# A scan on one core: A turned by full transposes, channel sums by a block-diagonal matrix, the first inverse by a permutation

### Which function is being tuned?

```python
def wkv_scan(state0, r, dec, k, v, kk, a, reverse):
    def step(S, inp):
        d_t, k_t, v_t, kk_t, a_t = inp[:5]
        sa = jnp.einsum("bhvk,bhk->bhv", S, -kk_t)
        S = (S * d_t[:, :, None, :] + sa[..., None] * (kk_t * a_t)[:, :, None, :]
             + v_t[..., None] * k_t[:, :, None, :])
        out = jnp.einsum("bhvk,bhk->bhv", S, inp[5]) if emit else None
        return S, out
    return lax.scan(step, state0, xs, reverse=reverse)

def rwkv_readout(o, r, v, k_sum, g, r_k, ln_g, ln_b, w_o):
    mean = jnp.mean(o, axis=-1, keepdims=True)
    var = jnp.mean(jnp.square(o - mean), axis=-1, keepdims=True)
    o = (o - mean) * lax.rsqrt(var + GN_EPS)
    o = o * ln_g + ln_b                                   # per head of 64
    bonus = jnp.sum(r * k_sum * r_k, axis=-1, keepdims=True) * v
    return ((o + bonus) * jax.nn.silu(g)) @ w_o
```

### What was edited?

Four things change in the scan. The tile that holds A and R keeps each of them contiguous, and A is turned in 6 transposes of 128x128 instead of 24 products of 64x64 with the identity. The sums over the 64 channels of a head take one product with a block-diagonal 128x128 matrix in place of two with 64x64. For the first level of the inverse, GpSimd masks the product that already stands in SBUF (`pair_blocks`), and TensorE multiplies it with a matrix that swaps neighbouring rows; VectorE reads the result with each pair of columns swapped and adds the identity. It replaces 24 products of 64x64, two masked evictions and two adds. The first inverse moves in TensorE's order from between `Q(3)` and `chain(p, 7)` to behind `Q(4)`, and `p_start` in VectorE's order to behind `next_state(w3, 10)`. ScalarE copies the turned A in eight pieces instead of two.

```diff
@@ -59,7 +59,7 @@
 
 CT, NCONST = {}, 0
 for _n, _w in (("ident", 128), ("ones", 128), ("ones64", 128),
-               ("gla_mask", 128), ("ident2", 64), ("centre", 64), ("ident4", 32), ("inv_mask", 7 * 64), ("wkv_mask", 2 * 128)):
+               ("gla_mask", 128), ("ident2", 64), ("centre", 128), ("ident4", 32), ("inv_mask", 6 * 64), ("swap", 128), ("wkv_mask", 2 * 128)):
     CT[_n] = (NCONST, _w)
     NCONST += _w
 
@@ -78,10 +78,10 @@
     put("gla_mask", (i // CH == j // CH) & (i <= j))
     s, t = i % 64, j % 64
     put("ident2", (s == t)[:, :64])
-    put("centre", ((s == t) - 1.0 / CH)[:, :64])
+    put("centre", (i == j) - (i // 64 == j // 64) / CH)
     put("ident4", (i % 32 == j)[:, :32])
     m = [((s // (2 * b) == t // (2 * b)) & (s // b != t // b))[:, :64] for b in (1, 2, 4, 8, 16, 32)]
-    m = [m[0] & (t < s)[:, :64], m[0] & (t > s)[:, :64], *m[1:]]
+    put("swap", i == (j ^ 1))
     put("inv_mask", np.concatenate(m, 1))
     w = []
     for strict, incl in ((s < t, s <= t), (s > t, s >= t)):
@@ -1785,7 +1785,7 @@
         NLV = 5
         NCHAIN = NSTEP - 2
         XX = take(8, HALFC, 2, 2, CH)
-        AR = [take(NSTEP, 2, CH) for _ in range(3)]
+        AR = [take(2, NSTEP, CH).rearrange("p x u t -> p u x t") for _ in range(3)]
         AW = [take(NSTEP, 2, CH) for _ in range(2)]
         PT = [take(NSTEP, CH) for _ in range(2)]
         PQ = [take(NSTEP, CH) for _ in range(2)]
...
@@ -1857,8 +1845,8 @@
         FILLS = (("WU", 2), ("WU", 3), ("WU", 0), ("WU", 1), ("P1", 0), ("P1", 1), ("BT", 0), ("BT", 1), ("MR", 2), ("MR", 3),
                  ("NP", 0), ("NP", 1), ("MR", 0), ("MR", 1), ("P2", 0), ("P2", 1), ("KT", 0), ("KT", 1), ("G", 0), ("G", 1), ("G", 2), ("G", 3), ("AV", 0),
                  ("AV", 1), ("P3", 0), ("P3", 1), ("VT", 0), ("VT", 1), ("KS", 0), ("KS", 1), ("G", 4), ("G", 5),
-                 ("A", 0), ("A", 1), ("RC", 0), ("RC", 1), ("BO", 0), ("BO", 1), ("P4", 0), ("P4", 1), ("AT", 0), ("AT", 1),
-                 ("RS", 0), ("RS", 1), ("P5", 0), ("P5", 1), ("PI", 0), ("PI", 1), ("O", 0), ("O", 1))
+                 ("RC", 0), ("RC", 1), ("BO", 0), ("BO", 1), ("P4", 0), ("P4", 1), ("AT", 0), ("AT", 1),
+                 ("A", 0), ("A", 1), ("RS", 0), ("RS", 1), ("P5", 0), ("P5", 1), ("PI", 0), ("PI", 1), ("O", 0), ("O", 1))
 
         def fill_unit(name, p):
 
@@ -1950,20 +1938,15 @@
             def p_turned(lv):
                 def job(w, e):
                     if lv == 0:
-                        pe.wait_ge(p_started, 2 * (w + 1))
+                        for a_half in range(2):
+                            pe.wait_ge(*read_at("A", w, a_half))
                     else:
                         pe.wait_ge(pq_ready, level(w, lv - 1, 1))
                     name = f"P{lv}" if lv else "PI"
                     turned(name, lambda w, j: PQ[w % 2][:, 2 * j:2 * j + 2, :].rearrange("p s t -> p (s t)"))(w, e)
                 return job
 
-            def a_turned(w, e):
-                room_for(pe, "AT", w, e)
-                o = bank3(fill_bank("AT", w, e))
-                for q in range(HALFC):
-                    for h in range(2):
-                        last = mm(o[HS[h], q, :], AR[w % 3][HS[h], HALFC * e + q, 0, :], idh(h))
-                last.then_inc(*done_inc("AT", w, e))
+            a_turned = turned("AT", lambda w, j: AR[w % 3][:, 2 * j:2 * j + 2, 0, :].rearrange("p s t -> p (s t)"))
 
             def channel_sums(name, weight, src):
 
@@ -1971,27 +1954,25 @@
                 def job(i, e):
                     room_for(pe, name, i, e)
                     o = PS[:, fill_bank(name, i, e) * 512:fill_bank(name, i, e) * 512 + HALFC * CH]
-                    for h in range(2):
-                        last = mm(o[HS[h]], weight(h), src(i)[HS[h], cols(e)])
-                    last.then_inc(*done_inc(name, i, e))
+                    mm(o, C(weight), src(i)[:, cols(e)]).then_inc(*done_inc(name, i, e))
                 return job
 
...
-                channel_sums("KS", onesh, lambda i: RS)(i, e)
+                channel_sums("KS", "ones64", lambda i: RS)(i, e)
 
...
-            def first_inverse(w):
-                for h in range(2):
-                    room_for(pe, "A", w, h)
-                o = [bank3(fill_bank("A", w, h)) for h in range(2)]
-                for j in range(HALFC):
-                    for par in range(2):
-                        for h in range(2):
-                            last = mm(o[h][HS[par], j, :], AR[w % 3][HS[h], 2 * j + par, 0, :], XX[HS[h], bk_plane(w), j, 0, par, :])
-                            if (j, par) == (HALFC - 1, 1):
-                                last.then_inc(*done_inc("A", w, h))
+            def first_inverse(w, e):
+                room_for(pe, "A", w, e)
+                pe.wait_ge(pairs_masked, w + 1)
+                first = fill_bank("A", w, e) * 512
+                mm(PS[:, first:first + HALFC * CH], C("swap"), PQ[w % 2][:, half(e), :].rearrange("p q t -> p (q t)")).then_inc(*done_inc("A", w, e))
 
...
@@ -2197,7 +2174,6 @@
                 at(products, "G", p, 2)
                 chain(p, 6)
                 Q(3)
-                at(first_inverse, "A", p)
                 chain(p, 7)
                 both(centred, "RC")
                 both(bonus_sums, "BO")
@@ -2207,6 +2183,7 @@
                 both(a_turned, "AT")
                 chain(p, 9)
                 Q(4)
+                both(first_inverse, "A")
                 both(square_sums, "RS")
                 chain(p, 10)
                 both(p_turned(5), "P5")
@@ -2312,21 +2289,19 @@
                     n = level(w, lv, h)
                     v.wait_ge(q_done, n)
                     if lv == 0:
-                        v.wait_ge(p_started, 2 * (w + 1))
+                        for e in range(2):
+                            v.wait_ge(*read_at("A", w, e))
                     else:
                         v.wait_ge(pq_ready, n - 2)
                     pq = PQ[w % 2][:, h::2, :]
                     vtt(pq, bank3(h), pq, ALU.add).then_inc(pq_ready, 1)
 
             def p_start(w):
-                for h in range(2):
-                    v.wait_ge(*done_at("A", w, h))
-                    vtt(PQ[w % 2][:, h::2, :], bank3(fill_bank("A", w, h)), first_mask(w % 2)).then_inc(*read_inc("A", w, h))
-
-            def p_diagonal(w):
-                for h in range(2):
-                    v.wait_ge(*read_at("A", w, h))
-                    vtt(PQ[w % 2][:, h::2, :], PQ[w % 2][:, h::2, :], identb, ALU.add).then_inc(p_started, 1)
+                ones = C("ident2").rearrange("p (o t u) -> p o t u", o=1, u=2).broadcast_to([P, HALFC, CH // 2, 2])
+                for e in range(2):
+                    v.wait_ge(*done_at("A", w, e))
+                    o = bank3(fill_bank("A", w, e)).rearrange("p q (t u) -> p q t u", u=2)[:, :, :, ::-1]
+                    vtt(PQ[w % 2][:, half(e), :].rearrange("p q (t u) -> p q t u", u=2), o, ones, ALU.add).then_inc(*read_inc("A", w, e))
 
             def normal_out(i):
                 v.wait_ge(rt_ready, i + 1)
@@ -2385,12 +2360,8 @@
                     next_state(w3, 6)
                 if two:
                     inverse_update(w2, 3)
-                if one:
-                    p_start(w1)
                 if three:
                     next_state(w3, 7)
-                if one:
-                    p_diagonal(w1)
                 if one and w1 % 2 == 1:
                     for e in range(2):
                         bonus_values(w1 // 2, e)
@@ -2404,6 +2375,8 @@
                     inverse_update(w2, 4)
                 if three:
                     next_state(w3, 10)
+                if one:
+                    p_start(w1)
                 if wc < NUNIT:
                     cumulate(wc)
                 if fill_unit("RC", p - 1) is not None:
@@ -2438,7 +2411,12 @@
 
             def a_turned(w, e):
                 a.wait_ge(*done_at("AT", w, e))
-                act(AW[w % 2][:, half(e), 0, :], bank3(fill_bank("AT", w, e)), ACT.Copy).then_inc(*read_inc("AT", w, e))
+                first = fill_bank("AT", w, e) * 512
+                o = PS[:, first:first + 3 * P].rearrange("p (j h k) -> p h j k", j=3, h=2)
+                for q in range(2):
+                    for h in range(2):
+                        last = act(AW[w % 2][HS[h], HALFC * e + q:HALFC * e + HALFC:2, 0, :], o[HS[q], h], ACT.Copy)
+                last.then_inc(*read_inc("AT", w, e))
 
             def av_copy(w, e):
                 a.wait_ge(*done_at("AV", w, e))
@@ -2589,7 +2567,16 @@
         def scan_pool(gp):
 
             def maskb6(lv):
-                return C("inv_mask", (lv + 2) * CH, CH).rearrange("p (o s t) -> p o s t", o=1, s=1).broadcast_to([P, 3, 2, CH])
+                return C("inv_mask", (lv + 1) * CH, CH).rearrange("p (o s t) -> p o s t", o=1, s=1).broadcast_to([P, 3, 2, CH])
+
+            def pair_blocks(w):
+                for j in range(6):
+                    gp.wait_ge(*read_at("G", w, j))
```

(21 more changed lines are left out.)

### What did one profiled run look like?

The page is one execution under the profiler, slowest core; times in us unless marked ns, Lnnn a source line. Parts: engine busy times, 40 slices in busy tenths (PEclk is TensorE's granted clock), DMA queues, the critical chain, the costliest instruction groups (busy, mean ns, idle before and its releaser), DMA issues. The chain is left out here.

```text
span 2808.7 us, 66348 instructions
## 1 busy us (share of the span) xinstructions
PE 2512.4 (89%) x28704; PEld 1935.4 (69%) x28704; DVE 1519.4 (54%) x2491; ACT 1099.4 (39%) x1771; POOL 735.1 (26%) x422
## 2 busy tenths in 40 slices
PE   7998899999889995888888887889999999898997
PEld 5776577777667784777777776768788655475666
DVE  4744589863652213556666663344542466525975
ACT  4633321152453433455545543334422344323133
POOL 2422301422212225555545551100000000032132
PEclk9999999999899996999999999989999999998998
DMA  4224344434335531111111100633522100044431
GB/s 159 83 68 135 128 135 124 122 105 162 116 125 183 201 122 59 43 43 55 38 54 54 32 15 26 240 129 103 159 79 86 57 0 1 11 173 139 137 109 68
DMA packets 90286, 272.63 MB, mean 97 GB/s; under 512 B 13584, under 2 KB 14608, under 8 KB 89872
## 3 DMA queue, kind: packets, MB, share of 16 engines
q1 hardware_dynamic: 73104, 229.25, 25.6%
q10 hardware_dynamic: 16896, 39.16, 4.0%
HBM read 203.01 MB, written 36.70 MB: 85 GB/s over the span
## 5 line engine op out<-in xcount | busy, mean ns | idle before, releaser
L375 PE MATMUL ps<-h_parts_conv,w_parts_one 128*128 128x512 f32 x3168 | 579.8, 343 | 16.9 <-DVE h_parts_conv L361 13.7
L375 PEld LDWEIGHTS ps<-h_parts_conv,w_parts_one 128*128 128x128 f32 x3168 | 492.4, 190 | 107.5 <-issue 24.1
L375 PE MATMUL ps<-scratch_scan 64*64 64x64 f32 (+1 forms) x16704 | 383.1, 234 | 96.2 <-issue 56.1
L375 PEld LDWEIGHTS ps<-scratch_scan 64*64 64x64 f32 x16704 | 345.9, 137 | 139.5 <-issue 105.8
L372 ACT ACTIVATE scratch_scan<-ps 128x384 f32<-128x384 f32 x560 | 238.4, 495 | 331.7 <-PE ps L375 180.3
L443 POOL TENSOR_TENSOR w_parts_one<-ring,w_parts_one 128x1024 fp32r<-128x1024 f32 x83 | 208.2, 2509 | 581.4 <-ACT w_parts_one L372 581.3
L375 PE MATMUL ps<-h_parts_attn,w_parts_rwkv_out 128*128 128x512 f32 (+1 forms) x1536 | 329.2, 373 | 4.6 <-DVE h_parts_attn L369 4.6
L375 PEld LDWEIGHTS ps<-h_parts_attn,w_parts_rwkv_out 128*128 128x128 f32 x1536 | 263.2, 189 | 64.0 <-issue 9.4
L443 POOL TENSOR_TENSOR w_parts_rwkv_out<-ring,w_parts_rwkv_out 128x1024 fp32r<-128x1024 f32 x31 | 74.6, 2409 | 812.5 <-ACT w_parts_rwkv_out L372 812.5
L369 DVE SCALAR_TENSOR_TENSOR scratch_conv<-scratch_conv,vec 128x512 f32<-128x512 f32 (+1 forms) x408 | 252.6, 691 | 0.2
L372 ACT ACTIVATE w_parts_rwkv_out<-ring 128x1024 fp32r<-128x1024 f32 x104 | 109.5, 1056 | 344.0 <-PE ps L375 325.8
(11 more groups left out here) (219 smaller groups left out, 3263.6 us busy)
## 6 DMA issues: line engine op xcount, KB each, us to landing
ring<-in_weights SPq DMA_DIRECT2D x311, 512.0 KB, 3.7
rwkv_spill<-scratch_conv ACTq DMA_DIRECT2D x64, 384.0 KB, 2.3
stream<-rwkv_spill SPq DMA_DIRECT2D x64, 384.0 KB, 3.6
scratch_conv<-scratch_conv SPq DMA_DIRECT2D x120, 103.1 KB, 2.2
scratch_conv<-scratch_conv SPq DMA_DIRECT2D x120, 67.4 KB, 2.0
x_spill<-stream ACTq DMA_DIRECT2D x16, 384.0 KB, 2.5
kept_gate<-scratch_attn ACTq DMA_DIRECT2D x64, 64.0 KB, 2.6
y_spill<-scratch_scan SPq DMA_DIRECT2D x8, 384.0 KB, 2.5
```

Of the source, the lines that this page charges most:

```text
L375: return nc.tensor.matmul(o, l, r, start=start, stop=stop)
```

### What were the times without the change?

| what | value |
|---|---|
| time, median of 3 | 2811.43 us (2810.41 to 2815.81) |
| span of the profiled execution | 2808.7 us |
| TensorE busy, whole span | 2512.4 us (89%) |
| scan, from the first to the last record on its tiles | about 1074 to 1754 us |
| 1150 to 1650 us: TensorE / VectorE / ScalarE / GpSimd busy | 422.46 / 318.74 / 254.36 / 274.69 us of 500 |
| granted clock there | 1.00 |

### Faster or slower?

Slower: a run takes 1.4% more time than it did.

| kernel | median | against the kernel before, same chip |
|---|---|---|
| before | 2813.62 us (4 runs) | |
| changed | 2853.34 us (2848.83 to 2856.66, 4 runs) | ratio 1.0135, interval 1.0118 to 1.0151 |

The change makes the kernel slower by 1.35%, 39.7 us by the medians. Forecast were 2827 us, at most 2844. The added time lies in the scan: the last 64x64 product on its tiles starts at 1784.8 us, before at 1747.8.

The account below looks back on a forecast made before the run. TensorE's order bounds the scan (422 of 500 us busy). Standstill 3.7, permutation 1.3 and about 1 us wait, less savings and old wait, were put at 3 us, about 2 after hidden gaps; eight units +16: 2827 us, 2808 to 2844.

Parts of the forecast that it names:

- the side: Whole kernel: the change makes it slower, chance 0.65, against 0.18 faster and 0.17 within 0.2%.
- The wait for GpSimd: First inverse, every second unit: TensorE stands still some 3.7 us for the masking behind the two products of B.
- the work behind the standstill: TensorE after the wait for the masking: the permutation's four records of 384 columns, estimated at 0.32 us each, 1.3 us.
- The deduction for hidden gaps: Some of TensorE's 47.6 us of issue gaps hide in the standstill, leaving about 2 of 3 us.
- The way to 2798 us: Scan: 94 fewer records a unit shorten issue gaps, the standstill swallows the rest, about 2798 us; chance of faster 0.18.
- The wait for VectorE's late adds: Behind the permutation: the transposes of the new inverse wait about 1 us more for VectorE's adds.
- Savings on TensorE: Scan: small; turning A about 1.0 down to 0.7 us, first inverse loses 1.0 us of records, sums cost as before.
- the old wait: Kernel before: TensorE ended the last level near 1533.5 and started the last transposes at 1534.39; subtracted from the added time.

### Why the side was right and the size too small

**Main cause.** The change made the kernel slower (2813.62 to 2853.34 us, ratio 1.0135) since in every second unit TensorE stands still 4.3 us for a masking that GpSimd does behind two other products of 1.8 us each, and since the granted clock of TensorE falls to half in that standstill, which loses about 3 us more. With the masking alone moved ahead of both products the kernel took 2805.12 us (ratio 0.998), at a clock of 1.00 from 1150 to 1650 us.

**The wait for GpSimd: right, and 0.6 us short.** The prediction read from the trace before that in every second unit the products of B end late, put a masking of 1.82 us behind them, and had a standstill of 3.7 us. The trace shows 4.33.

**The step that failed: the work behind the standstill was priced at the full clock.** The prediction had 1.3 us for the permutation's four records. They took 2.90, the twelve transposes behind it 2.81 instead of 1.53. The granted clock went from 1.00 to 0.50 while the engine stood still and came back some 6.8 us later. With six unused products put into the standstill the clock stayed at 1.00, the permutation took 1.53 us, and two units took 82.80 us instead of 86.24. Those 3.4 us per two units were missing from the sum, and they are the largest part of what it lacked. The Trainium skill, page "TensorE: Matmul & The Clock Gate", section "HAM oscillation — how this bites in real kernels", describes the pattern: a matrix kernel waits between bursts for its data, and each burst then begins at half the clock. The trace agrees, with 0.50 behind each of the six waits of 4.3 us from 1215 to 1646 us; here the wait is for another engine. In the kernel before the longest gap of TensorE from 1150 to 1650 us was 2.19 us, and the clock was 1.00 around it.

**The deduction for hidden gaps: not borne out.** The prediction let about 1 us of TensorE's gaps without a named cause vanish in each standstill. From 1190 to 1660 us these came to 46.7 us before and 35.9 after, but to 33.2 with the masking moved, where there is no standstill at all. They shrank where the number of records fell, with a standstill or without, so nothing shows that the standstill hid any.

**The way to 2798 us: not taken.** The prediction held it possible that fewer records would shorten these gaps enough to make the kernel faster. With the masking moved the gaps were shorter, but two units took only 0.4 us less than before (78.45 against 78.87).

**The wait for VectorE's late adds: smaller.** It was put at 1 us. It is 0.56 us where the clock is full, and at half the clock the transposes of the other inverse cover it.

**Savings on TensorE: right in kind.** The prediction called them small. A is turned in 0.88 us instead of 1.57 (it had about 1.0 down to 0.7), the block-diagonal sums take 1.56 us for four records where eight on half tiles took 1.51, and the permutation costs 1.56 us (1.3 in the prediction) where about 1.0 was removed. The Trainium skill, page "TensorEngine Tiling (Array Packing)", section "Key Properties", says that different tiles can run their products in parallel. The trace agrees: two half tiles side by side left the full array nothing to win. Turning and sums alone gave 2803.75 us, ratio 0.9985, and two units with everything and the masking moved take 78.45 us against 78.87 before.

**The sum.** The prediction had 2 us for each of eight such units, 16 in all. The 2 were not its terms added up: 3.7 of standing still, 1.3 of permutation and 1 of waiting for VectorE, less 1.3 of saved work and 0.9 of the old wait, make 3.8 and not 3, before the 1 us of gaps that it took off. In the trace two units take 7.37 us more: 4.3 of waiting and the 3.4 of half clock that the unused products gave back make 7.7, less the 0.4 by which two units are shorter without a standstill. Of the scan's 37.0 us (last 64x64 product at 1784.8 instead of 1747.8 us), 36.8 come in five of these periods. What lies ahead of them is 5.4 us shorter (the product of B from which they are counted starts at 1209.61 us instead of 1215.01) and what lies behind 5.6 us longer. In the last of the eight units there is no such wait, as GpSimd has no next unit to prepare. Why the first part is shorter was not tried; from 1110 to 1130 us the granted clock was 1.00 there and 0.70 before.

### What carries over to other kernels?

When a product of TensorE gets a new input from another engine, look where that input stands in that engine's own order, and what the engine is waiting for ahead of it; the same masking cost 44 us (by the ratios 1.0135 and 0.998) or nothing that shows, depending on whether it stood behind GpSimd's wait for a third engine or inside it. A standstill of TensorE is to be priced with the clock behind it: here 4.3 us of waiting cost 7.4. Two products on half tiles that already ran side by side were not made cheaper by one on the full array (1.51 us before, 1.56 after).

### What did the runs show of the hardware that was not expected?

The clock's fall goes with the standstill, not with the amount of work in the unit. With the same dependence and unused products in the gap it stayed at 1.00 around each of these places, and with the masking moved, without a standstill and without added work, it was 1.00 from 1150 to 1650 us. How long it stays at half differs from one standstill to the next: from 1214.2 to 1221.0 us in one, and from 1473.6 to 1477.0 us in another, though both waits took 4.3 us. The changed kernel in the second of these, TensorE's stretches (busy time, granted clock, DMA share, GB/s):

```profile
1473.00:1473.50 0.50, 0.00 (x0) 1.00 0.00 0
1473.50:1474.00 0.50, 0.13 (x1) 0.58 0.00 0
...
1476.50:1477.00 0.50, 0.50 (x5) 0.51 0.00 0
1477.00:1477.50 0.50, 0.50 (x8) 1.00 0.00 0
```

So equal waits don't cost the same: behind the six waits of 4.3 us from 1215 to 1646 us lie 3.1 to 6.2 us of work at half the clock, an estimated 1.6 to 3.1 us lost each.
